# Output products of the first token group: the rounded weights times both parts of the activations in one matmul of 512 columns

## What was changed

Where group A makes output products (the down product of each of its four feed-forward blocks, and the output projection of layer 0, which has no gate), `w_hi` is multiplied by `m_hi` and `m_lo` in a single matmul of 2 x 256 columns, which fills a whole PSUM bank. `w_lo` by `m_hi` stays a matmul of 256 columns into the first half. VectorE adds the first half to `x` as before, and then the second half with one more instruction. The two parts of the activations are placed in one tensor each (`x_both`, `h_both`). Group B, the gate and up products and the gated projections stay as they are.

```diff
-    T.x_hi = sb("x_hi", [P, KT, NT], F32R)
-    T.x_lo = sb("x_lo", [P, KT, NT], F32R)
+    T.x_both = sb("x_both", [P, 2, KT, NT], F32R)
+    T.x_hi, T.x_lo = T.x_both[:, 0], T.x_both[:, 1]
...
-    T.h_hi, T.h_lo = sb("h_hi", [P, 8, NMAX], F32R), sb("h_lo", [P, 8, NMAX], F32R)
+    T.h_both = sb("h_both", [P, 2, 8, NMAX], F32R)
+    T.h_hi, T.h_lo = T.h_both[:, 0], T.h_both[:, 1]
...
+def columns_times_both(T, pe, u, out, both, n, ready=None):
+
+    kt = T.pieces[u].shape[1]
+    for k in range(kt):
+        if ready is not None:
+            sem, value = ready
+            pe.wait_ge(sem.h, value + k + 1)
+        w_hi, w_lo = (w[:, u % RING, k * P:(k + 1) * P] for w in (T.w_hi, T.w_lo))
+        m = both(k)
+        if k:
+            pe.matmul(out[:, 0:n], w_lo, m[:, 0], start=False, stop=False)
+        mm = pe.matmul(out[:, 0:2 * n].rearrange("p (s n) -> p s n", s=2), w_hi, m, start=(k == 0), stop=(k == kt - 1))
+        if not k:
+            mm = pe.matmul(out[:, 0:n], w_lo, m[:, 0], start=False, stop=False)
     return mm
...  ffn_tensor
-            columns_times(T, pe, u, T.ps[:, bank, 0:g.n], lambda k: T.h_hi[:, k, 0:g.n],
-                          lambda k: T.h_lo[:, k, 0:g.n], True, True,
-                          (T.h_done, Q.h) if d == 0 else None).then_inc(T.w_used.h, 1)
+            ready = (T.h_done, Q.h) if d == 0 else None
+            if g is A:
+                columns_times_both(T, pe, u, T.ps[:, bank, :], lambda k: T.h_both[:, :, k, 0:g.n], g.n, ready)\
+                    .then_inc(T.w_used.h, 1)
+            else:
+                columns_times(T, pe, u, T.ps[:, bank, 0:g.n], lambda k: T.h_hi[:, k, 0:g.n],
+                              lambda k: T.h_lo[:, k, 0:g.n], True, True, ready).then_inc(T.w_used.h, 1)
...  ffn_vector
-            dve.scalar_tensor_tensor(xd, xd, 2.0 * ALPHA if Q.part == 0 else 1.0, T.ps[:, T.banks[o], 0:g.n],
-                                     ALU.mult, ALU.add).then_inc(T.res_done.h, 1)
+            last = dve.scalar_tensor_tensor(xd, xd, 2.0 * ALPHA if Q.part == 0 else 1.0, T.ps[:, T.banks[o], 0:g.n],
+                                            ALU.mult, ALU.add)
+            if g is A:
+                T.dve_chain(dve, last)
+                last = dve.tensor_tensor(xd, xd, T.ps[:, T.banks[o], g.n:2 * g.n], ALU.add)
+            last.then_inc(T.res_done.h, 1)
...  Out, out_tensor, out_vector: the same for the projection without a gate
+        self.both = g is A and not self.gated
```

More of the change, by code:

```diff
@@ L286, in columns_times @@
                       first and k == 0, last and k == kt - 1)
+    return mm
+def columns_times_both(T, pe, u, out, both, n, ready=None):
[11 more added lines that the diff above has]
+            mm = pe.matmul(out[:, 0:n], w_lo, m[:, 0], start=False, stop=False)
     return mm
@@ L623, in out_tensor @@
             bank = bank_of(T, pe, o + s)
-            columns_times(T, pe, u + s, T.ps[:, bank, 0:g.n], lambda k: T.x_hi[:, k, g.cols],
-                          lambda k: T.x_lo[:, k, g.cols], True, True).then_inc(T.w_used.h, 1)
+            if R.both:
+                columns_times_both(T, pe, u + s, T.ps[:, bank, :], lambda k: T.x_both[:, :, k, g.cols], g.n)\
+                    .then_inc(T.w_used.h, 1)
+            else:
+                columns_times(T, pe, u + s, T.ps[:, bank, 0:g.n], lambda k: T.x_hi[:, k, g.cols],
+                              lambda k: T.x_lo[:, k, g.cols], True, True).then_inc(T.w_used.h, 1)
         yield
@@ L657, in out_vector @@
         dve.wait_ge(T.affine_done.h, R.x_whole)
-        dve.scalar_tensor_tensor(T.x[:, d, g.cols], T.x[:, d, g.cols], 2.0 * ALPHA if R.gated else ALPHA, y, ALU.mult,
-                                 ALU.add)\
-           .then_inc(T.res_done.h, 1)
+        xd = T.x[:, d, g.cols]
+        last = dve.scalar_tensor_tensor(xd, xd, 2.0 * ALPHA if R.gated else ALPHA, y, ALU.mult, ALU.add)
+        if R.both:
+            T.dve_chain(dve, last)
+            last = dve.tensor_tensor(xd, xd, T.ps[:, T.banks[o], g.n:2 * g.n], ALU.add)
+        last.then_inc(T.res_done.h, 1)
         yield
```

## The program it belongs to

```python
def swiglu(x, w_gate, w_up, w_down):
    return (jax.nn.silu(x @ w_gate) * (x @ w_up)) @ w_down
...
  x <- LN0(alpha*x + 0.5*SwiGLU_1(x))
  x <- LN1(alpha*x + Mix_l(x))      # layer 0: [attention || retention] @ w_out
  x <- LN2(alpha*x + 0.5*SwiGLU_2(x))
```

## Baseline

| | |
|---|---|
| time, median of 3 | 2528.83 us (2525.87 to 2530.12) |
| profiled execution, its own time | 2529.85 us |
| its span in the trace | 2528.2 us |
| PE busy | 2406.3 us (95%), 18811 matmuls |
| DVE busy | 1628.0 us (64%), 2536 instructions |
| ACT busy | 1086.1 us (43%) |
| granted TensorE clock | 0.982 of full speed |
| chain that ended last | PE 78%, DVE 12%, issue 3%, ACT 3%, DMA 2% |
| DMA | 417.31 MB, mean 165 GB/s |

### Its profile

How to read it: one execution, slowest core, us unless ns; L and a number is a source line. 1 busy time by engine, 2 the same in 40 slices (tenths; PEclk the granted TensorE clock), 3 DMA queues, 4 the chain that set the end, 5 groups by cost and what they waited for, 6 DMA issues and landing times.

```text
span 2528.2 us, 46326 instructions
## 1 busy us (share of the span) xinstructions
PE 2406.3 (95%) x18811; PEld 2268.4 (90%) x18811; DVE 1628.0 (64%) x2536; ACT 1086.1 (43%) x1663; POOL 458.9 (18%) x532
## 2 busy tenths in 40 slices
PE   7999999999998999999999999999999889999998
PEld 6988998999787777789999999999999889999997
DVE  4787776665764555567686566466656585587555
ACT  3433455433553333443254534554433537354333
POOL 4896800002100111200111101021001000121000
PEclk9999999999999999999899999999999999999999
DMA  8667776445346777644566556555555556555553
GB/s 179 176 177 190 205 198 192 125 117 143 116 136 207 221 239 226 164 123 128 142 175 175 164 148 208 169 153 150 154 149 148 169 165 215 156 158 146 150 150 96
DMA packets 676278, 417.31 MB, mean 165 GB/s; under 512 B 31555, under 2 KB 639683, under 8 KB 676067
## 3 DMA queue, kind: packets, MB, share of 16 engines
q1 hardware_dynamic: 669538, 393.98, 54.1%
q0 software_dynamic: 6528, 20.37, 2.5%
HBM read 395.51 MB, written 18.78 MB: 164 GB/s over the span
## 4 chain that ended last, share of the span: by engine, by line
PE 78%; DVE 12%; issue 3%; ACT 3%; DMA 2%; SPq 2%; POOL 0%; POOLq 0%; ACTq 0%; DVEq 0%
PE ps L256 21%; PE ps L257 20%; PE ps L258 20%; DVE w_lo L251 4%; PE ps L881 2%; PE ps L882 2%; PE ps L883 2%; ACT w_hi L242 2%; PE ps L2280 1%; PE ps L1593 1%; PE ps L1642 1%; DMA w_raw<-in_ffn_w_up 1%; DVE x L531 1%; PE ps L1614 1%; DVE h_lo L435 1%
## 5 line engine op out<-in xcount | busy, mean ns | idle before, releaser
L251 DVE TENSOR_TENSOR w_lo<-w_raw,w_hi 128x1024 fp32r<-128x1024 f32 (+1 forms) x648 | 825.0, 1278 | 623.9 <-ACT w_hi L242 620.9
L256 PE MATMUL ps<-x_hi,w_hi 128*128 128x256 f32 (+1 forms) x3200 | 969.3, 303 | 49.4 <-DVE w_lo L251 35.9
L257 PE MATMUL ps<-x_lo,w_hi 128*128 128x256 f32 (+1 forms) x3200 | 955.9, 299 | 0.0
L258 PE MATMUL ps<-x_hi,w_lo 128*128 128x256 f32 (+1 forms) x3200 | 955.5, 299 | 0.0
L242 ACT ACTIVATE w_hi<-w_raw 128x1024 fp32r<-128x1024 f32 (+1 forms) x648 | 669.6, 1035 | 553.8 <-PE ps L258 399.5
L256 PEld LDWEIGHTS ps<-x_hi,w_hi 128*128 128x128 f32 x3200 | 616.2, 193 | 68.4 <-DVE w_lo L251 53.6
L257 PEld LDWEIGHTS ps<-x_lo,w_hi 128*128 128x128 f32 x3200 | 616.7, 193 | 1.1 <-issue 0.2
L258 PEld LDWEIGHTS ps<-x_hi,w_lo 128*128 128x128 f32 x3200 | 616.1, 193 | 0.0
L256 PE MATMUL ps<-h_hi,w_hi 128*128 128x256 f32 (+1 forms) x1408 | 423.9, 301 | 12.3 <-DVE w_lo L251 9.5
L257 PE MATMUL ps<-h_lo,w_hi 128*128 128x256 f32 (+1 forms) x1408 | 414.5, 294 | 0.0
L258 PE MATMUL ps<-h_hi,w_lo 128*128 128x256 f32 (+1 forms) x1408 | 414.4, 294 | 0.0
(11 more groups left out here) (263 smaller groups left out, 2192.8 us busy)
## 6 DMA issues: line engine op xcount, KB each, us to landing
w_raw<-in_ffn_w_gate SPq DMA_DIRECT2D x176, 512.0 KB, 4.2
w_raw<-in_ffn_w_up SPq DMA_DIRECT2D x176, 512.0 KB, 3.9
w_raw<-in_ffn_w_down SPq DMA_DIRECT2D x128, 512.0 KB, 4.0
w_raw<-in_w_in_ab SPq DMA_DIRECT2D x56, 512.0 KB, 4.0
w_raw<-in_ffn_w_down SPq DMA_DIRECT2D x64, 384.0 KB, 3.5
arena<-in_cache_k SPq DMA_DIRECT2D x64, 256.0 KB, 4.2
arena<-in_cache_v POOLq DMA_DIRECT2D x64, 256.0 KB, 4.8
w_raw<-in_w_out_ab SPq DMA_DIRECT2D x16, 512.0 KB, 3.9
```

The costliest lines, as they stand in the source:

```text
L251: dve.tensor_tensor(T.w_lo[:, u % RING, 0:n], T.w_raw[:, u % RAW, 0:n], T.w_hi[:, u % RING, 0:n].bitcast(F32), ALU.subtract).then_inc(T.w_ ...
L256: pe.matmul(out, w_hi, m_hi, start=first, stop=False)
L257: pe.matmul(out, w_hi, m_lo, start=False, stop=False)
L258: return pe.matmul(out, w_lo, m_hi, start=False, stop=last)
```

## Timing with the edit

About level: a run takes 0.39% more time than it did.

| | before | changed |
|---|---|---|
| time, median | 2528.12 us (2525.87 to 2530.12, 6 runs) | 2539.24 us (2533.81 to 2541.06, 6 runs) |
| ratio | | 1.0039, 95% interval 1.0026 to 1.0052 |
| span of the profiled execution | 2528.2 us | 2538.2 us |

What follows compares the result with a forecast made beforehand. TensorE was taken to bound the kernel where the change acts. A gain of 6.9 us less charges of 2 us and 1.5 us left 3.4 us, so 2525.4 us, with a range from 2519 to 2533 us.

Steps and rivals of the forecast that it cites:

- most of it should vanish: Group A's output products: most of the 48 us of added VectorE work fits where VectorE idles or ScalarE rounds.
- the 48 us of added VectorE work: Second adds of group A: 104 VectorE instructions, each about 416 ns plus some 40 ns of wait, 48 us in all.
- 578 us in which VectorE was idle ahead of the weights' rests: VectorE before the weights' rests: idle for 578 us, nearly all until ScalarE has rounded.
- charged 2 us for stretches where VectorE is late already: Where attention, norms or the input load are woven in, VectorE is late already: 2 us charged for added work.
- The gain of 6.9 us: TensorE in group A's output products: 704 in feed-forward blocks and 64 in the projection, 768 x 8.9 ns = 6.9 us.
- 8.9 ns for each product: Each product of a weight tile in group A: 353.3 ns become 344.4 ns, one matmul and one weight load fewer.
- TensorE as the bound: Where the change acts, TensorE bounds the kernel: busy for 95% of the span, 78% of the chain that ended last.
- the matmuls of these products follow one another without a gap: In group A's output products, TensorE's matmuls were said to run back to back, no gap between them.
- The length of the new instruction: Each added VectorE instruction in group A's output products: about as long as the first add, 416 ns.
- the 40 ns of its wait: Between the first and the second add on VectorE: a wait of some 40 ns for each added instruction.
- To take 1.5 us off the gain: Stretches of the first block where TensorE waits for weights anyway: 1.5 us of the gain charged as lost.
- The case against the forecast: A quarter of the 48 us, 12 us, lands ahead of rests TensorE waits for: 2534 us; slower by over 0.2%: chance 0.17.

## Afterwards

### Why the prediction was wrong

**The main cause.** The kernel got slower because of the 104 VectorE instructions that add the second half: where VectorE had no idle time, each made the next weights' rest, for which TensorE waits, or other work that TensorE waits for, some 0.45 us later. The whole change cost 0.39% (0.26 to 0.52%). With the wide matmuls kept and the second add taken out, the time was that of before, 2527.71 us, ratio 0.9995 (0.9986 to 1.0004). With the old matmuls and one more VectorE instruction at the same places, the kernel took 2543.1 us, 0.62% longer (0.46 to 0.77%).

**The step that failed: "most of it should vanish".** The forecast set the 48 us of added VectorE work against 578 us in which VectorE was idle ahead of the weights' rests, and charged 2 us for stretches where VectorE is late already; measured, the adds cost some 11 us (0.39% slower with them, 0.05% faster without them). The 578 us is a sum over the whole span. In the stretches where norms, retention or the like are woven into group A's output products there is no idle time: in the 8 output products of group A in the second part of the third feed-forward block (8 such products are a set below) a step of VectorE (rest 1.2 us, add 0.4 us, four norm instructions 1.9 us) took 3.32 us without a gap. The new add made it 3.77 us, and TensorE's pieces, the weights of one output product each, went from 3.32 to 3.77 us with it. In the last part of the fourth block four pieces went from about 3.53 to 3.98 us. In the first part of the third block, where the retention is woven in, the set grew by 2.2 us, and TensorE's waits for VectorE's retention work from 3.5 to 6.0 us. These three sets alone make 5.3 us, the same within 0.1 us in every kernel that had the second instruction there and 0 within 0.1 us in those that had not; the projection adds about 1.4 us, with 1.2 us of scatter. In most of the sets where VectorE has room the adds do vanish: with the change made only in seven sets that had not lost, 56 adds gave a ratio of 0.9993 (0.9984 to 1.0002). Even among these some cost came up behind the set: after the first part of block 4 two steps of VectorE without a gap went from 5.60 to 6.05 and from 5.17 to 5.62 us, and the first two gate and up pieces from 2.94 to 3.41 and from 5.17 to 5.63 us. So the charge was not too small everywhere; it was some 0.45 us for each add in a few places and nearly nothing in the others.

**The gain of 6.9 us was mis-sized, twice.** (The product 768 x 8.9 ns is 6.8 us, and 104 instructions of 456 ns are 47 us, not 48; neither slip matters here.) First, 8.9 ns for each product came from adding the pace of wide matmuls among wide ones (226.7 ns) to that of narrow ones among narrow ones (117.8 ns). A wide and a narrow one in turn took 346.7 ns at best and 350 ns over whole pieces, against 353.3 ns before in the set of the 350 ns: 3.3 ns, so some 768 x 3.3 = 2.5 us if it were so everywhere. In other sets the kernel before already ran at 350 ns a product and gained 1 ns or nothing. The Trainium skill, "TensorE: Matmul & The Clock Gate", section "Wait — 56ns, not 53.3ns?", puts what a matmul at 2.4 GHz pays beside its columns at about 2.5 ns; by that, estimated, one matmul less in each of 768 products gains 1.9 us. By that rule the trace, with 3.3 ns at best at a granted clock of 1.00 (2.4 GHz), agrees in size. Second, the forecast took TensorE as the bound in nearly all of these products. Its step that the matmuls of these products follow one another without a gap does not hold: of the 104 pieces 39 ran at TensorE's own pace before (under 2.95 us for 8 products, under 2.25 us for 6); the others waited for weights or for VectorE, or had other TensorE work between them, beside which the gain can still come through (0.21 and 0.24 us in the first two sets of block 4). With the second adds taken out the kernel gained 0.05%, 1.3 us, in an interval from 3.5 us gained to 1.0 us lost. In its trace the nine sets of blocks 1, 3 and 4 got shorter by 0.96 us together, 1.8 ns for each of their 528 products; at that rate, estimated, 768 products gain 1.4 us.

**What held.** The length of the new instruction was right, 421 ns against 416 ns for the first add, and so was the 40 ns of its wait: 0.45 us a step. The Trainium skill, "VectorE: DVE Perf Modes", section "The TRN2 errata — SBUF-src ops pay a fixed extra latency per instruction", gives (N + 151) / 0.96 ns for a float32 tensor_tensor add, measured there at N = 512 and 2048; by it, estimated, an add of N = 256 takes 424 ns. The trace agrees with 421 ns. To take 1.5 us off the gain, because TensorE waits for weights in the first block anyway, stood on no row and came out partly by luck: with the second adds taken out its three sets got shorter by 0.2 us only, but there even the pieces that did not wait gained 1 ns a product. The case against the forecast had been named: that 12 of the 48 us land ahead of rests that TensorE waits for, 2534 us. It was in the main the case that came, some 11 us, in part ahead of retention work and not of rests, with a smaller gain on TensorE and so a later end, 2539 us.

**What stays open.** The sums of the sets explain some 7 us of the 11 us by the adds. The gate and up products behind the first part of blocks 1 and 4 took about 1 us longer in the three kernels that had the second instruction just ahead of them (the changed one, the old matmuls with one more instruction, and the change in seven sets), and no longer in the two that had it not; how the delay is handed on was not followed in block 1. The remaining 2 us were not placed: sets of the second block differ by over 1 us between kernels that are alike there. The old matmuls with one more VectorE instruction came out 4 us above the changed one, more than the 1.4 to 2.5 us of TensorE's gain, but their intervals overlap.

### What to carry to other kernels

Before work is moved from the busiest engine to one with idle time, read that idle time from the very stretch where the new instruction will stand: a step without a gap on the second engine takes the added length whole, however idle that engine is on average. When a saving is the overhead of one instruction, read it from the same mixture of shapes and in several places, and do not count pieces that wait for another engine. The sum of one wait over the whole kernel may hardly move (45.4 and 47.7 us) while the kernel slows; the waits of single stretches, and the distance between the starts of the same work in two traces, show where.

### What was not expected of the hardware

A wide matmul in turn with a narrow one did not keep the pace that it has among its like: 230 to 233 ns are left for it when 117 ns are taken for the narrow one (346.7 and 350 ns for the pair), against 226.7 ns among 512-column matmuls. Dropping one matmul and one weight load of three therefore gave 3.3 ns of 353.3 ns at best, under 1%.
